# Stick-breaking attention: the value products of a group of four tiles issued in one step instead of two

### Which function is being tuned?

```python
for i in range(S // Q_BLOCK):                 # Q_BLOCK = 128, so 8 query tiles a head
    q_blk = q[:, :, q0:kv_len]                # q0 = 128 * i, kv_len = q0 + 128
    z = jnp.einsum("bhqd,bhkd->bhqk", q_blk, k_pre) * scale
    log_rest = jnp.where(strict, jax.nn.log_sigmoid(-z), 0.0)
    suffix = lax.cumsum(log_rest, axis=3, reverse=True) - log_rest
    a = jnp.where(strict, jnp.exp(jax.nn.log_sigmoid(z) + suffix), 0.0)
    outs.append(jnp.einsum("bhqk,bhkd->bhqd", a, v_pre))
```

### What was edited?

The function that issues the value products loses its parameter for the half. It is called in every second step, and issues all products of the group there, between the two turns of that step; in the next step the two turns follow each other directly. Waits and counts of semaphores are the same, but for the signal at the end, which comes in the first of the two steps.

```diff
-            def values(w, part):
+            def values(w):
                 hp, b = group_at(w)
-                if part == 0:
-                    pe.wait_ge(s_aT, copied(4 * w + 3))
-                    if w:
-                        pe.wait_ge(s_o_out, w)
+                pe.wait_ge(s_aT, copied(4 * w + 3))
+                if w:
+                    pe.wait_ge(s_o_out, w)
                 n = 2 * b + 2
-                for j in range(part * n // 2, (part + 1) * n // 2):
+                for j in range(n):
...
-                if part:
-                    mm.then_inc(s_o, 1)
+                mm.then_inc(s_o, 1)
...
-                if VALUE_LAG <= k < M // 2 + VALUE_LAG:
-                    values(*divmod(k - VALUE_LAG, 2))
+                if VALUE_LAG <= k < M // 2 + VALUE_LAG and (k - VALUE_LAG) % 2 == 0:
+                    values((k - VALUE_LAG) // 2)
```

### What did one profiled run look like?

How to read it: one execution, slowest core, us unless ns; L and a number is a source line. 1 busy time by engine, 2 the same in 40 slices (tenths; PEclk the granted TensorE clock), 3 DMA queues, 4 the chain that set the end, 5 groups by cost and what they waited for, 6 DMA issues and landing times.

```text
span 1986.3 us, 25179 instructions
## 1 busy us (share of the span) xinstructions
PE 1952.2 (98%) x9260; PEld 1609.3 (81%) x9260; DVE 1347.9 (68%) x1841; ACT 881.0 (44%) x1572; POOL 624.9 (31%) x466
## 2 busy tenths in 40 slices
PE   7999999999999999999999999999999999999998
PEld 6888888887887788767788888888888888878887
DVE  6765556549799855698545655477656556579897
ACT  6534333334445434578434443344433343334444
POOL 1354545530002235476211000231645546400001
PEclk9999999999999999999999999999999999999999
DMA  4223223235601113673334322232223232275102
GB/s 154 80 75 96 85 69 101 67 123 212 213 2 64 59 53 96 202 193 84 113 121 132 102 64 64 76 94 64 85 70 99 66 90 80 64 259 175 64 0 85
DMA packets 221250, 198.53 MB, mean 100 GB/s; under 512 B 7708, under 2 KB 172104, under 8 KB 221128
## 3 DMA queue, kind: packets, MB, share of 16 engines
q1 hardware_dynamic: 219952, 194.80, 31.5%
q10 hardware_dynamic: 1176, 2.12, 0.3%
HBM read 157.05 MB, written 39.85 MB: 99 GB/s over the span
## 4 chain that ended last, share of the span: by engine, by line
PE 61%; DVE 5%; ACT 1%; issue 1%; DMA 0%; POOL 0%; ACTq 0%; DVEq 0%; POOLq 0%
PE ps L1140 18%; PE ps L1142 18%; PE ps L1141 18%; PE ps L1513 2%; PE ps L1496 1%; DVE wb_lo L2212 1%; PE ps L1477 1%; PE ps L1476 1%; ACT wb_hi L1670 1%; DVE sr_lo L2212 0%; PE ps L1636 0%; ACT aT L1670 0%; DVE tr_lo L2212 0%; PE ps L1163 0%; DVE act_lo L2212 0%
## 5 line engine op out<-in xcount | busy, mean ns | idle before, releaser
L2212 DVE TENSOR_TENSOR w_lo<-st,w_hi 128x512 fp32r<-128x512 f32 x160 | 174.4, 1091 | 177.3 <-ACT w_hi L1670 177.3
L1140 PE MATMUL ps<-T_hi,w_lo 128*128 128x512 f32 x640 | 249.4, 390 | 0.5 <-issue 0.3
L1141 PE MATMUL ps<-T_lo,w_hi 128*128 128x512 f32 x640 | 249.0, 389 | 0.0
L1142 PE MATMUL ps<-T_hi,w_hi 128*128 128x512 f32 x640 | 249.0, 389 | 0.0
L1140 PE MATMUL ps<-tr_hi,sr_lo 128*128 128x512 f32 x616 | 242.0, 393 | 3.9 <-DVE tr_lo L2212 3.1
L1142 PE MATMUL ps<-tr_hi,sr_hi 128*128 128x512 f32 x616 | 239.8, 389 | 0.0
L1141 PE MATMUL ps<-tr_lo,sr_hi 128*128 128x512 f32 x616 | 239.8, 389 | 0.0
L1140 PE MATMUL ps<-B_hi,w_lo 128*128 128x512 f32 x576 | 225.9, 392 | 3.8 <-DVE B_lo L2212 2.8
L1141 PE MATMUL ps<-B_lo,w_hi 128*128 128x512 f32 x576 | 224.9, 390 | 0.0
L1142 PE MATMUL ps<-B_hi,w_hi 128*128 128x512 f32 x576 | 224.8, 390 | 0.0
L1140 PE MATMUL ps<-act_hi,wb_lo 128*128 128x512 f32 x384 | 152.4, 397 | 2.0 <-DVE wb_lo L2212 1.9
(11 more groups left out here) (340 smaller groups left out, 4233.3 us busy)
## 6 DMA issues: line engine op xcount, KB each, us to landing
gate_raw<-in_ffn_w_gate SPq DMA_DIRECT2D x44, 512.0 KB, 5.2
up_raw<-in_ffn_w_up SPq DMA_DIRECT2D x44, 512.0 KB, 5.1
h_spill<-up_s SPq DMA_DIRECT2D x66, 256.0 KB, 2.0
piece_A<-in_ffn_w_down SPq DMA_DIRECT2D x32, 512.0 KB, 4.7
piece_B<-h_spill SPq DMA_DIRECT2D x32, 512.0 KB, 6.2
wb_raw<-in_w_out SPq DMA_DIRECT2D x16, 512.0 KB, 4.0
wb_raw<-in_mem_w_kv SPq DMA_DIRECT2D x16, 512.0 KB, 3.8
wb_raw<-in_mem_w_q SPq DMA_DIRECT2D x16, 512.0 KB, 4.0
```

What stands on the lines that cost most here:

```text
L1140: pe.matmul(to, w_lo, m_hi, start=first, stop=False, skip_group_check=joins)
L1141: pe.matmul(to, w_hi, m_lo, start=False, stop=False, skip_group_check=joins)
L1142: return pe.matmul(to, w_hi, m_hi, start=False, stop=last, skip_group_check=joins)
L2212: return dve.tensor_tensor(to, value, plain(hi), ALU.subtract)
```

### What were the times without the change?

| | |
|---|---|
| time, median of three runs | 1988.51 us |
| the profiled execution: its time, its span | 1988.16 us, 1986.3 us |
| granted TensorE clock, mean share of full speed | 0.997 |
| TensorE matmul busy | 1952.2 us (98%) |
| VectorE busy | 1347.9 us (68%) |
| ScalarE busy | 881.0 us (44%) |
| GpSimd busy | 624.9 us (31%) |
| value products (line 1513), first and last start | 850.2 and 962.5 us |
| turns (line 1496), first and last start | 846.3 and 954.4 us |

### What did the forecast say?

TensorE was taken to bound the stage. 3.6 us lost in the short groups minus 1.7 us saved in the long ones gave about +2 us on 1988.5: 1990.5 us, range 1986.5 to 1995.

### Faster or slower?

Change in run time: +0.23%.

The changed kernel takes 1993.24 us (median of 14 runs, 1992.17 to 1994.39) against 1988.49 us (14 runs of the kernel before, 1987.79 to 1989.67): 4.75 us more, a ratio of 1.0023 with a 95% interval of 1.0017 to 1.0030. The profiled execution has a span of 1992.6 us.

What follows compares the result with a forecast made beforehand.

Steps and rivals of the forecast that it cites:

- main term: Short groups, over four pairs of heads: 4 x 0.89 = 3.6 us lost.
- TensorE bounds the stage, and ScalarE's copy ends its waits there: Whole stage: TensorE busy 14.65 of 15 us, waiting 0.35 us for ScalarE's copy in a group's second step.
- In the short groups the second step gains nothing and the first one grows: Loss of 0.66 us beside turns of 5 and 6 blocks, 0.23 us beside 7 and 8; 3.6 us in all.
- In the long groups one entry into the block is saved: Long groups' product block: one entry of 0.21 us saved for each group, 8 x 0.21 = 1.7 us.
- I expect no new wait: Long groups' turned tiles have one piece each; the second turn needs only a copy of the step before, no added wait.
- The way to about 1996 us: Long groups wait too, 12-instruction group loses its moved half: some 1.0 us a head pair, no entry saved.
- The end of the stage, taken as a fourth like period: Short-group loss counted alike for all four pairs of heads, the last included: 0.89 us each.

### Why was the prediction right in its main term and short by half?

In what follows, a group is four tiles; the short groups have 1 and 2 or 3 and 4 key blocks, the long ones 7 and 8 or 5 and 6. The products of a group stand beside the turns (transposes) of the next group, so those of the short groups stand beside turns of 7 and 8 or of 5 and 6 blocks. A period is the time of one pair of heads, four groups, in the trace. The last stretch is the end of the stage, in which no scores are made any more.

The measured cause: the change takes TensorE's work out of steps whose length ScalarE sets, and puts it into steps whose length TensorE sets; and the steps left without products in the long groups then let TensorE run ahead of ScalarE and wait for it in the next group. The whole change costs 4.75 us (1988.49 to 1993.24). With the short groups alone in one piece the kernel took 2.6 us more, with the long groups alone 2.1 us more. The forecast was 1990.5 us, range 1986.5 to 1995, added up from 3.6 us lost in the short groups and 1.7 us saved in the long ones. So the long groups are what it had wrong: they cost 2.1 us instead of saving 1.7. The time lies inside the range, on the slower side, and the forecast rise of 2 us is less than half of the measured one. That it lies inside owes something to luck: the short groups cost 1 us less than forecast, which made up for part of the miss. The rise is 0.24%, and slower by over 0.2% had been given a chance of 0.21.

- **TensorE bounds the stage, and ScalarE's copy ends its waits there: right.** Over three periods TensorE's waits before turns for those copies grew from 2.1 to 6.8 us.
- **In the short groups the second step gains nothing and the first one grows: right.** When the changed kernel repeated the moved products in their old place, its time stayed as it was (1992.79 against 1993.24 us, period 28.81 against 28.80), which shows that they were free there. With the short groups alone merged, the pair of steps beside the turns of 5 and 6 blocks grew by 0.65 us (8.43 to 9.08), where 0.66 was forecast. Beside 7 and 8 blocks it grew by 0.12 us (7.80 to 7.92), where 0.23 was forecast. The forecast also counted four like pairs of heads; the start of the stage, which has the first of these turns, lost nothing (13.36 us before, 13.18 with the short groups merged).
- **In the long groups one entry into the block is saved: right in sum.** With the long groups alone merged, their pairs of steps went from 6.30 and 5.27 us to 6.18 and 4.97: 0.42 us a pair of heads, as much as twice the 0.21 forecast for each, but 0.12 and 0.30 and not evenly.
- **"I expect no new wait" in the long groups: the step that failed.** It was true of the group itself and wrong one group later. I looked only at whether the second turn finds its bank free, not at what ScalarE does meanwhile. During a block of 2.6 or 3.5 us in one piece TensorE issues neither a turn nor a score, and ScalarE goes idle (1.81 us in the trace, and 3.08 us at the longer block). After it TensorE passes through a step without products in about 1.2 or 1.4 us, while ScalarE works off what has piled up, and meets a late copy in the next group. With the long groups alone merged, the next group's steps, in which nothing had changed, grew by 0.62 us (7.80 to 8.42) beside 7 and 8 blocks and by 0.19 us (8.43 to 8.62) beside 5 and 6 blocks: 0.81 us lost a period, against the 0.42 saved.
- **The way to about 1996 us** that the prediction named, long groups that run into ScalarE's copies, was this mechanism, but it put the loss into the long group's own steps, with no entry saved. The entries were saved, and the wait came one group later.
- **The end of the stage, taken as a fourth like period: too small.** Without scores between the turns there is nothing else to cover ScalarE's copies. The last stretch grew by 1.67 us (16.91 to 18.58), where a period of the sum had 0.47. The three full periods grew by 1.0 us each.

That ScalarE's lateness comes from where the long block stands is shown by moving the block alone. Behind both turns of its step it brought the end of the stage back (18.58 to 17.44 us) and not the periods (28.76 against 28.80). Behind the next step's scores it brought both down (17.43 and 28.33 us), took away the wait before the turn of 8 blocks (0.40 us) and brought the kernel to 1990.49 us. So beside the turns of 7 and 8 blocks it is the next step's scores that ScalarE misses during the block, and at the end, where there are none, it is the second turn. The smaller loss, beside the turns of 5 and 6 blocks, neither move took away: 9.30 us with the block behind the scores, 9.24 with the change. There, too, TensorE waits for a copy, 0.2 us in each period, but no run shows how to avoid it.

The Trainium skill, in its page "Perfetto Trace Analysis", section "Optimization Strategy", says that where the contended engine changes over time, interleaving the stretches may help. The trace agrees on a scale of single steps: split products beside every turn cost 27.79 us a period, the same products in one step 28.80.

### What carries over to other kernels?

Filler work on the busiest engine is worth most where that engine would wait for another; merging two pieces of filler saves an entry each (here some 0.2 us) and costs the rest of the second piece wherever that covered a wait (here 0.65 us). Before merging, follow the other engine through the merged block: if nothing that it needs is issued in that time, its work piles up, and the bill comes in the next steps, which the diff doesn't touch. If a long block must be in one piece, issue what the other engine needs next ahead of it; here that took the period from 28.80 to 28.33 us.

### What did the runs show of the hardware that was not expected?

Nothing of the hardware as such: the granted clock was 1.00 of full speed in the windows of this stage before and after. The steadiness of the schedule was unexpected: in the changed kernel the waits of 1.15, 0.40 and 0.71 us come back in every one of the three periods to the hundredth of a microsecond, and the wait of 0.56 us at the end of the stage is the same in the traces of all seven kernels. So differences of 0.1 us a period can be read from a single trace where the time of a whole execution varies by 2 us.
